# A decoder layer in which 24 matmul operands that fill only part of TensorE's rows are padded with zeros to all 128

## The chip, the cores and the metric

The kernel runs on one core of one Trainium2 chip. The metric is the device time of one launch in microseconds (us), lower is better. A core has TensorE (PE in the profile, with PEld for its loads of stationary weights), VectorE (DVE), ScalarE (ACT), GpSimd (POOL) and SyncE (SP), which here issues the DMA transfers. Each works through its own list of instructions in order; between engines they wait on semaphores.

## The reference, cut to what matters

One layer for 256 tokens of width 2048. The input projection `z = h @ w_in` feeds two mixers, whose outputs go through `w_out`; then come attention over 256 memory tokens, a mixture of 32 experts, and a last norm. Two products matter here. In the RWKV mixer (16 heads of width 64, done in 4 groups of 4 heads) the gate has an inner width of 160, which is 128 + 32:

```python
G_RANK = 160
g = jax.nn.sigmoid(gd) @ g_up            # (256, 160) @ (160, 1024)
...
return (y * g).astype(z.dtype)
```

In the sparse attention (8 heads, 2 key-value groups, queries in 2 tiles of 128 tokens) the compressed branch has `n_cmp = (256 - 32) // 16 + 1 = 15` compressed keys and values:

```python
o_c = jnp.einsum("bqgpc,bcgd->bqgpd", p_c.astype(v_cmp.dtype), v_cmp)   # sum over 15
o = (gb[:, :, 0, :, :, None] * o_c + gb[:, :, 1, :, :, None] * o_s
     + gb[:, :, 2, :, :, None] * o_w)
```

## The kernel before, in words

The work is written out engine by engine, with semaphores by hand; nothing is reordered by a scheduler. The stages follow one another: input projection and RWKV (from the start to about 423 us of the profile), norm of the memory tokens and compression (to about 464 us), sparse attention (464 to 678 us), `w_out`, memory attention, routing, and experts (from about 1020 us to the end).

RWKV and sparse attention are chains of small products with steps on DVE and ACT between them. While PE would wait for such a step it works off *fills*: matmuls of the big projections, 3 for each 128-deep chunk (a high and a low part of each operand), in numbers fixed beforehand by the lists `GAPS` and `GAPS2`. `gap()` and `gap2()` in PE's program emit them; they appear at lines L888, L899 and L906. ACT (L1701) and DVE (L2129) split the weights of later fills into the two parts meanwhile, in calls of `gap()` in their own programs.

**The gate (L1146 to L1156).** For each group `g` PE waits for DVE's `yc`, forms head sums (L975: 8 matmul records of 2 columns), and then computes the gate for two pairs of heads `pi` into one bank: first 128 of the 160 rows (L1151), then the last 32 (L1153). It marks `("g", g)`, runs a fill of 5 chunks (15 matmul records), waits for DVE's `vn` (the square root on ACT at L1776 and DVE's L2297 to L2302 stand before that), and spreads the result (L983). `gup[:, 0, :]` and `gup[0:32, 1, :]` hold the gate weights of one group; SP reloads them per group in `load_up` (L693 to L700). `gds` holds the gate's input, written once by ACT (L1722, L1723) and DVE (L2173, L2174).

**The values (L1231 to L1246).** For each of the 16 pairs of head and token tile (`HT`), `nsa_values(i)` adds into `o` the products of transposed probabilities `t_` with values: 2 or 4 products of 128 rows (L1242), then one of 15 rows for the compressed branch (L1245). `t_` is half of `pT`; ACT copies the transposed probabilities into it (L1849 for the 128-row tiles, L1850 for the 15 rows). `vcmp` holds the 15 compressed values, written by DVE at L2342. After each call PE runs a fill.

All these operands are float32, and a float32 product shows in the trace as two matmul records with a weight load each.

POOL builds constants at the start (clearing, masks, two split pieces of the first weights marked `("first", 0)` and `("first", 2)`), helps in RWKV, and prepares biases for the attention, marked `nsa`, on which DVE waits at L2349. `pool_c` counts POOL's marks in order.

Of the kernel before, what the change touches and what calls it, by code (L numbers as in the profile page):

```python
# [27 lines left out]
P = 128  # L28
T, D = 256, 2048
# [6 lines left out]
NCMP = (T - CMP) // STRIDE + 1  # L36
# [40 lines left out]
def decoder_layer(nc, x_in, mem, ln1_g, w_in, cmp_pos_k, cmp_w1_k, cmp_w2_k, cmp_pos_v, cmp_w1_v,  # L77
# [5 lines left out]
    with ctx:  # L83
        def sem(name):
            return ctx.enter_context(nc.semaphore(name))
# [40 lines left out]
        ident = fixed.take(P)  # L126
# [9 lines left out]
        warm = fixed.take(2)  # L136
        warmed = fixed.take(16)
        start = FIXED
# [9 lines left out]
        masks = r1.take(9, CH)  # L148
# [6 lines left out]
        gds = r1.take(2, T)  # L155
        waup = r1.take(256)
        gup = r1.take(2, 256)
# [48 lines left out]
        vcmp = r2.take(2, P)  # L206
# [3 lines left out]
        pT = r2.take(2, 5, P)  # L210
# [4 lines left out]
        sums = r2.take(2, 4)  # L215
# [125 lines left out]
        bank = [banks[:, i, :] for i in range(8)]  # L341
# [82 lines left out]
        TOKMAJOR = ("vs", "vw", "mv")  # L424
        act_proj = Progress(sem("act_projection_copied"), keys)

        pool_c = Progress(sem("pool_constants"), ["warm", "clear", "ident", ("first", 0), ("first", 2), "masks", "nsa", "sums", "moe"])
        pe_c = Progress(sem("pe_params"), ["ln1", "prm", "gates"])
        dve_c = Progress(sem("dve_params"), ["ln1", "prm", "mixm", "gds", "gates"])
        act_c = Progress(sem("act_params"), ["tm"])  # L430
# [224 lines left out]
        def _(sp):  # L655
# [35 lines left out]
            load(1)  # L691

            def load_up(g):  # L693
                if g:
                    sp.wait_ge(*pe_rw.at(("g", g - 1)))
                cs = slice(g * 256, g * 256 + 256)
                sp.dma_start(waup[0:64, :], rwkv_w_up[0, :, cs]).then_inc(s_up, 16)
                sp.dma_start(waup[64:P, :], rwkv_a_up[0, :, cs]).then_inc(s_up, 16)
                sp.dma_start(gup[:, 0, :], rwkv_g_up[0, 0:P, cs]).then_inc(s_up, 16)
                sp.dma_start(gup[0:32, 1, :], rwkv_g_up[0, P:, cs]).then_inc(s_up, 16)  # L700
# [162 lines left out]
        def _(pe):  # L863
# [94 lines left out]
            for n in range(FIRST):  # L958
                if n:
                    gap()  # L960
                if n == FIRST - 2:
                    pe.wait_ge(*act_proj.at("misc2"))
                    for tt in range(NT):
                        mm = pe.matmul(bank[3][:, 32 * tt:32 * tt + 24], gate_rows[32:56, tt * P:tt * P + P],
                                       ident[32:56, 32:56], start=True, stop=True)
# [20 lines left out]
            for g in range(NGRP):  # L986
# [163 lines left out]
                for pi in range(2):  # L1150
                    pe.matmul(bank[5][:, pi * T:pi * T + T], gup[:, 0, pi * P:pi * P + P], gds[:, 0, :],  # L1151
                              start=True, stop=False)
                    mm = pe.matmul(bank[5][:, pi * T:pi * T + T], gup[0:32, 1, pi * P:pi * P + P], gds[0:32, 1, :],  # L1153
                                   start=False, stop=True)
                mm.then_inc(*pe_rw.mark(("g", g)))
                gap()  # L1156
# [75 lines left out]
            def nsa_values(i):  # L1232
                h, tt = HT[i]
                pe.wait_ge(*act_a.at(("t", i)))
                if i:
                    pe.wait_ge(*act_a.at(("o", i - 1)))
                t_ = pT[:, i % 2]
                o = bank[7][:, 0:P]
                n = 0
                for j in range(2):  # L1240
                    for kt in range(tt + 1):
                        pe.matmul(o, t_[:, 2 * j + kt, :], vsw[:, j, kt, (h // 4) * P:(h // 4) * P + P],  # L1242
                                  start=n == 0, stop=False)
                        n += 1
                pe.matmul(o, t_[0:NCMP, 4, :], vcmp[0:NCMP, h // 4, :], start=False, stop=True)\  # L1245
                  .then_inc(*pe_a.mark(("o", i)))  # L1246

            for i in range(NHT + 2):
# [375 lines left out]
        def _(act):  # L1624
# [200 lines left out]
            for i in range(NHT + 2):  # L1825
                if i < NHT:
                    h, tt = HT[i]
                    nk = P * (tt + 1)
                    act.wait_ge(*dve_a.at(("m", i)))
                    if i >= 2:  # L1830
                        act.wait_ge(*pe_a.at(("t", i - 2)))
                    p_, s_, m_, a_ = pr[:, i % 2], sm[:, i % 2], mxs[:, i % 2], sums[:, i % 2]
                    A(p_[:, 2 * T:2 * T + NCMP], s_[:, 2 * T:2 * T + NCMP], ACT.Exp, bias=m_[:, 0:1], scale=SC)
                    for j in range(2):
                        ins = A(p_[:, j * T:j * T + nk], s_[:, j * T:j * T + nk], ACT.Exp, bias=m_[:, 1 + j:2 + j],
                                scale=SC, accum_out=a_[:, 1 + j:2 + j])
                    ins.then_inc(*act_a.mark(("e", i)))
                    if i == NHT - 1:
                        ready(ACT.Sqrt, 1)
                        rwkv_outputs_hi(0)  # L1840
                    gap2()
                if 0 < i <= NHT:
                    h, tt = HT[i - 1]
                    nk = P * (tt + 1)
                    act.wait_ge(*pe_a.at(("t", i - 1)))
                    if i >= 3:
                        act.wait_ge(*pe_a.at(("o", i - 3)))
                    t_ = pT[:, (i - 1) % 2]
                    nc.scalar.copy(flat(t_[:, 0:4]).rearrange("p (a b) -> p a b", a=2)[:, :, 0:nk], b2(5)[:, :, 0:nk])  # L1849
                    nc.scalar.copy(t_[0:NCMP, 4, :], bank[6][0:NCMP, 0:P]).then_inc(*act_a.mark(("t", i - 1)))  # L1850
                    if i == NHT:
                        rwkv_outputs_hi(1).then_inc(src_hi, 1)
                    gap2()
                if i > 1:
                    h, tt = HT[i - 2]
                    act.wait_ge(*pe_a.at(("o", i - 2)))
                    nc.scalar.copy(ya[:, tt, h * P:h * P + P], bank[7][:, 0:P]).then_inc(*act_a.mark(("o", i - 2)))
                    act.wait_ge(*act_a.at(("o", i - 2)))
                    if i > 2:
                        act.wait_ge(squared, i - 2)  # L1860
                    A(junk, ya[:, tt, h * P:h * P + P], ACT.Square, accum_out=rms_p[:, tt, h:h + 1])\
                        .then_inc(squared, 1)
                    gap2()
# [208 lines left out]
        def _(dve):  # L2072
# [264 lines left out]
            dve.wait_ge(*act_a.at("th"))  # L2337
            link(V.scalar_tensor_tensor(out=hcv, in0=hc3v, scalar=1.0, in1=hcv, op0=ALU.add, op1=ALU.mult))
            V.tensor_scalar(hcv, hcv, 0.5, None, ALU.mult).then_inc(*dve_a.mark("gelu"))
            dve.wait_ge(*pe_a.at("kv"))  # L2340
            V.tensor_copy(kcmp[:, 0:2 * NCMP], bank[3][:, 0:2 * NCMP])
            V.tensor_copy(flat(vcmp)[0:NCMP], bank[3][0:NCMP, P:3 * P]).then_inc(*dve_a.mark("kcmp"))  # L2342
# [3 lines left out]
            gap2()  # L2346

            SC = HD ** -0.5
            dve.wait_ge(*pool_c.at("nsa"))  # L2349
            for i in range(NHT + 2):  # L2350
                if i < NHT:
                    h, tt = HT[i]
# [400 lines left out]
        def _(pool):  # L2753
# [12 lines left out]
            link(select(ident, ALU.not_equal, 0, [[-1, P]], 1, fill=1.0))  # L2766
            G_.memset(zer.bitcast(F32), 0.0)
            G_.memset(zraw, 0.0).then_inc(*pool_c.mark("ident"))

            strict, prev, lower = wide[:, 0:2], wide[:, 2:8], wide[:, 8]  # L2770
            bds = {}
# [72 lines left out]
            ins.then_inc(*pool_a.mark("blk"))  # L2844

            pool.wait_ge(*dve_rw.at(("out", NGRP - 1)))
            for tt in range(NT):
                link(G_.memset(biasw[:, tt, :], 0.0))
                link(select(biasw[:, tt, :], ALU.is_ge, tt * P, [[-1, T]], 1, fill=BIG))
            G_.tensor_copy(biasw[:, 0, 0:1], biasw[:, 0, 0:1]).then_inc(*pool_c.mark("nsa"))  # L2850


            pool.wait_ge(pe_loop, NLT)
# [76 lines left out]
```

## Time and profile before

| | |
|---|---|
| device time, median of 3 runs | 1504.18 us (1502.48 to 1507.22) |
| span of the profiled execution, first to last instruction | 1500.7 us |
| median over that span | 3.5 us |
| PE busy | 1441.7 us (96%) |
| DVE, ACT, POOL busy | 728.9, 508.2, 138.9 us |
| chain of work that ended last | PE 90%, DMA 4%, DVE 2%, issue 2%, ACT 1% |
| TensorE clock granted, mean over the span | 0.988 |

The profile is of one execution, whose time outside the span is not shown apart. PE's busy time counts a matmul from its start to its modelled end, and matmuls overlap, so how long PE takes for a stretch is read from the starts. The chain names the work that ended last at each step, followed back from the end. The granted clock is a share of 2.4 GHz; its two levels are 1.0 and 0.5.

### The profile page before, as it was taken

Reading aid. Unit: us, or ns where it says so; the run is one execution under the profiler, and the core shown is the slowest. Engines: PE = TensorE matmul, PEld = TensorE weight load, DVE = VectorE, ACT = ScalarE, POOL = GpSimd, SP = SyncE. Lnnn points to the kernel's source line nnn. Section 1 sums busy time; section 2 is a strip of 40 time slices with the busy share of each in tenths; the row PEclk is TensorE's granted clock in tenths of the full one; section 3 lists DMA queues with packets and bytes.
Section 4 is the critical chain, followed back from the end, with each engine's and each line's share of the span. In section 5 each row is a group of like instructions: output and inputs, shape, how many; then the busy total and the mean of one; then the engine's idle time right before and its main releaser. Section 6 shows DMA issues by size and latency. Waiting matters only on the chain.

```text
span 1500.7 us, 27556 instructions
## 1 busy us (share of the span) xinstructions
PE 1441.7 (96%) x11917; PEld 1099.9 (73%) x11917; DVE 728.9 (49%) x1286; ACT 508.2 (34%) x876; POOL 138.9 (9%) x267
## 2 busy tenths in 40 slices
PE   7999999999999999999999999999999999989996
PEld 7998989989899999998879997875333333333332
DVE  4583946648347554555455334554333233223325
ACT  5543434325246454554444334432110110101003
POOL 7010010201110000000000000011212011110100
PEclk9999999999999999999999999999999999999998
DMA  8551332524275454445655515686999999999995
GB/s 247 170 169 59 121 115 69 166 66 153 74 233 181 152 169 138 144 159 181 222 168 168 169 55 186 230 340 249 379 421 421 421 421 421 421 421 422 421 412 220
DMA packets 161359, 351.01 MB, mean 234 GB/s; under 512 B 13824, under 2 KB 111706, under 8 KB 138330
## 3 DMA queue, kind: packets, MB, share of 16 engines
q1 hardware_dynamic: 161242, 349.30, 63.1%
q8 instruction: 91, 1.49, 0.4%
q14 instruction: 26, 0.21, 0.0%
HBM read 347.18 MB, written 2.10 MB: 233 GB/s over the span
## 4 chain that ended last, share of the span: by engine, by line
PE 90%; DMA 4%; DVE 2%; issue 2%; ACT 1%; SPq 0%; POOL 0%; DVEq 0%; POOLq 0%; ACTq 0%
PE banks L906 23%; PE banks L1439 14%; PE banks L1279 11%; PE banks L899 8%; PE banks L1475 7%; PE banks L1299 6%; PE banks L1517 4%; DMA expert_unit<-in_moe_w_down_dram 4%; PE banks L1067 1%; PE banks L926 1%; PE banks L1410 1%; PE banks L1324 1%; PE banks L1347 1%; PE banks L1050 1%; PE banks L1242 1%
## 5 line engine op out<-in xcount | busy, mean ns | idle before, releaser
L1439 PE MATMUL banks<-expert_unit,pair_entries 128*64 128x512 f32 x1024 | 242.7, 619 | 21.9 <-issue 21.1
L906 PE MATMUL banks<-hidden_lo_chunks,piece 128*128 128x256 f32 x928 | 263.3, 284 | 0.0
L1701 ACT CAST piece<-arena_fixed 128x1024 fp32r<-128x1024 f32 (+1 forms) x158 | 161.4, 1034 | 189.0 <-PE banks L906 148.1
L2129 DVE TENSOR_TENSOR piece<-arena_fixed,piece 128x1024 fp32r<-128x1024 f32 (+1 forms) x158 | 188.6, 1217 | 55.9 <-ACT piece L1701 55.4
L1439 PEld LDWEIGHTS banks<-expert_unit,pair_entries 128*64 128x64 f32 x1024 | 73.4, 141 | 162.5 <-issue 162.5
L906 PE MATMUL banks<-hidden_hi_low_chunks,piece 128*128 128x256 f32 x928 | 180.6, 293 | 0.0
L906 PE MATMUL banks<-hidden_hi_high_chunks,piece 128*128 128x256 f32 x928 | 179.3, 291 | 0.6 <-DVE hidden_lo_chunks L2112 0.6
L906 PEld LDWEIGHTS banks<-hidden_lo_chunks,piece 128*128 128x128 f32 x928 | 178.6, 192 | 0.0
L2395 DVE TENSOR_TENSOR loop_split<-arena_fixed,loop_split 128x2048 fp32r<-128x2048 f32 x48 | 107.9, 2288 | 110.8 <-ACT loop_split L1865 110.8
L906 PEld LDWEIGHTS banks<-hidden_hi_low_chunks,piece 128*128 128x128 f32 x928 | 145.3, 193 | 7.0 <-issue 3.8
L906 PEld LDWEIGHTS banks<-hidden_hi_high_chunks,piece 128*128 128x128 f32 x928 | 144.5, 192 | 7.1 <-issue 3.3
L2654 DVE TENSOR_TENSOR arena_phases<-arena_phases,banks 128x512 f32<-128x512 f32 x128 | 81.7, 680 | 136.6 <-PE banks L1517 136.6
L1279 PE MATMUL banks<-loop_split,act_over_concat 128*128 128x512 f32 x384 | 128.9, 390 | 2.4 <-issue 2.4
L1865 ACT CAST loop_split<-arena_fixed 128x2048 fp32r<-128x2048 f32 x48 | 89.8, 1929 | 87.2 <-PE banks L1279 58.8
L1995 ACT CAST down_hi_lo<-banks 128x512 fp32r<-128x512 f32 x64 | 37.5, 585 | 236.4 <-PE banks L1517 138.8
L1475 PE MATMUL banks<-expert_unit,hidden_turned 128*64 128x512 f32 x512 | 114.0, 594 | 1.6 <-DMA expert_unit<-in_moe_w_down_dram 1.6
L2646 DVE TENSOR_TENSOR down_hi_lo<-banks,down_hi_lo 128x512 fp32r<-128x512 f32 x64 | 44.1, 689 | 100.1 <-ACT down_hi_lo L1995 100.1
L1299 PE MATMUL banks<-act_over_concat,loop_split 128*128 128x256 f32 x512 | 92.3, 283 | 0.0
L899 PE MATMUL banks<-piece,hidden_lo_chunks 128*128 128x256 f32 x320 | 90.5, 283 | 0.0
L1475 PEld LDWEIGHTS banks<-expert_unit,hidden_turned 128*64 128x64 f32 x512 | 37.6, 137 | 72.0 <-issue 72.0
L1279 PE MATMUL banks<-loop_split,act_over_hT 128*128 128x512 f32 x256 | 89.3, 389 | 0.0
L1279 PEld LDWEIGHTS banks<-loop_split,act_over_concat 128*128 128x128 f32 x384 | 72.0, 188 | 17.6 <-issue 2.8
(406 smaller groups left out, 2079.1 us busy)
## 6 DMA issues: line engine op xcount, KB each, us to landing
expert_unit<-in_moe_w_gate_dram SPq DMA_DIRECT2D x60, 1024.0 KB, 22.5
expert_unit<-in_moe_w_up_dram SPq DMA_DIRECT2D x60, 1024.0 KB, 24.8
expert_unit<-in_moe_w_down_dram SPq DMA_DIRECT2D x52, 1024.0 KB, 22.4
arena_fixed<-in_w_in_dram SPq DMA_DIRECT2D x22, 2048.0 KB, 9.0
arena_fixed<-in_wk_mem_dram SPq DMA_DIRECT2D x8, 2048.0 KB, 9.1
arena_fixed<-in_wv_mem_dram SPq DMA_DIRECT2D x8, 2048.0 KB, 8.0
arena_fixed<-in_w_out_dram SPq DMA_DIRECT2D x8, 2048.0 KB, 8.0
arena_fixed<-in_wq_mem_dram SPq DMA_DIRECT2D x8, 2048.0 KB, 8.0
```

Source lines behind the costliest of these rows:

```text
L899: mm = pe.matmul(b[:, half * UC:half * UC + UC], hidden_x(x_, c)[:, half * P:half * P + P], w(w_)[:, k % 4, :], start=False, stop=r == 2 * ...
L906: mm = pe.matmul(b[:, half * T:half * T + T], w(w_)[:, k % 8, :], hidden_x(x_, c), start=c + t == 0 and n > 0, stop=c == NC - 1 and t == 2 ...
L1279: mm = pe.matmul(b, src(x_, cc)[:, half * P:half * P + P], lspl[2 * s + h][:, y_, c * WC:c * WC + WC], start=s + h + c + k == 0, stop=end)
L1299: mm = pe.matmul(b, lspl[2 * s + h][:, y_, at:at + P], src(x_, NC // 2 * h + c), start=h + c + k == 0, stop=h == 1 and c == NC // 2 - 1 an ...
L1439: mm = pe.matmul(bank[b][o, :].rearrange("p (g n) -> p g n", g=2), hs_pair[:, c, o], gate_up_unit(i(e))[:, :, c % (NC // 2), :], start=c = ...
L1475: mm = pe.matmul(bank[4 + q][o, :], tTs[:, turn, f, o], down_unit(i(e))[:, f, q * 512:q * 512 + 512], start=f == 0, stop=f == 1)
L1517: mm = pe.matmul(bank[b][:, :], Gt[:, turn, f % 2, :], osp[q % 2][:, half, :], start=half == 0, stop=half == 1)
L1701: nc.scalar.copy(piece_half(p, 0), raw_piece(p)).then_inc(piece_hi, 1)
L1865: nc.scalar.copy(lspl[2 * s + h][:, 0, :], slot(s)[:, h * HU:h * HU + HU]).then_inc(loop_hi, 1)
L2129: V.tensor_tensor(piece_half(p, 1), raw_piece(p), piece_half(p, 0).bitcast(F32), ALU.subtract)\
L2395: V.tensor_tensor(sl[:, 1, :], slot(s)[:, r:r + HU], sl[:, 0, :].bitcast(F32), ALU.subtract)\
L2654: return TT(xs, xs, bank[b][:, :], ALU.add)
```

## The change

The 32-row and 15-row operands get 128 rows whose additional rows are zero, and the two matmuls use all rows. The rows are cleared once by POOL: `gup[:, 1, :]` and `gds[:, 1, :]` near the start, `vcmp` after the last RWKV group, and plane 4 of both halves of `pT` after the compression's matmuls (mark `h`, the new mark `padded`). Later writes touch only the first 32 or 15 rows, so the zeros stay. Three waits order this: SP's first `load_up` waits for `("first", 0)`, DVE's wait for `nsa` moves ahead of the copies into `kcmp` and `vcmp`, and ACT waits for `padded` before its first copy into `pT`.

```diff
@@ SP
             def load_up(g):
-                if g:
-                    sp.wait_ge(*pe_rw.at(("g", g - 1)))
+                sp.wait_ge(*(pe_rw.at(("g", g - 1)) if g else pool_c.at(("first", 0))))
@@ PE
-                    mm = pe.matmul(bank[5][:, pi * T:pi * T + T], gup[0:32, 1, pi * P:pi * P + P], gds[0:32, 1, :],
+                    mm = pe.matmul(bank[5][:, pi * T:pi * T + T], gup[:, 1, pi * P:pi * P + P], gds[:, 1, :],
                                    start=False, stop=True)
@@ PE
-                pe.matmul(o, t_[0:NCMP, 4, :], vcmp[0:NCMP, h // 4, :], start=False, stop=True)\
+                pe.matmul(o, t_[:, 4, :], vcmp[:, h // 4, :], start=False, stop=True)\
                   .then_inc(*pe_a.mark(("o", i)))
@@ ACT
                         act.wait_ge(*pe_a.at(("o", i - 3)))
+                    if i == 1:
+                        act.wait_ge(*pool_c.at("padded"))
@@ DVE
+            dve.wait_ge(*pool_c.at("nsa"))
             dve.wait_ge(*pe_a.at("kv"))
             V.tensor_copy(kcmp[:, 0:2 * NCMP], bank[3][:, 0:2 * NCMP])
...
-            dve.wait_ge(*pool_c.at("nsa"))
             for i in range(NHT + 2):
@@ POOL
             G_.memset(zraw, 0.0).then_inc(*pool_c.mark("ident"))
+            G_.memset(gup[:, 1, :], 0.0)
+            G_.memset(gds[:, 1, :], 0.0)
...
             pool.wait_ge(*dve_rw.at(("out", NGRP - 1)))
+            G_.memset(vcmp, 0.0)
             for tt in range(NT):
...
             G_.tensor_copy(biasw[:, 0, 0:1], biasw[:, 0, 0:1]).then_inc(*pool_c.mark("nsa"))
+            pool.wait_ge(*pe_a.at("h"))
+            G_.memset(pT[:, :, 4, :], 0.0).then_inc(*pool_c.mark("padded"))
```

PE's list keeps every instruction at its place. On POOL, after the stages of RWKV, two clearing instructions join the list. Before (arena_phases is the memory area in which biases, `vcmp` and `pT` lie):

```order
L2842 TENSOR_TENSOR compress_blocks<-arena_phases,arena_fixed 128x15x16 x4
L2848 MEMSET arena_phases 128x256 [waits dve_rwkv]
L2759 AFFINE_SELECT arena_phases<-arena_phases 128x256 [waits pool_self]
L2848 MEMSET arena_phases 128x256 [waits pool_self]
L2759 AFFINE_SELECT arena_phases<-arena_phases 128x256 [waits pool_self]
L2850 COPY arena_phases<-arena_phases 128x1 [waits pool_self]
L2854 MEMSET arena_phases 128x256 [waits pe_loop]
```

and now, on the same engine at the same place:

```order
L2845 TENSOR_TENSOR compress_blocks<-arena_phases,arena_fixed 128x15x16 x4
L2850 MEMSET arena_phases 128x256 [waits dve_rwkv]
L2852 MEMSET arena_phases 128x256
L2760 AFFINE_SELECT arena_phases<-arena_phases 128x256 [waits pool_self]
L2852 MEMSET arena_phases 128x256 [waits pool_self]
L2760 AFFINE_SELECT arena_phases<-arena_phases 128x256 [waits pool_self]
L2854 COPY arena_phases<-arena_phases 128x1 [waits pool_self]
L2856 MEMSET arena_phases 128x2x128 [waits pe_nsa]
L2860 MEMSET arena_phases 128x256 [waits pe_loop]
```

`vcmp` is cleared first in this block (L2850), and the clearing of `pT` (L2856) stands last, behind a wait for PE. On ACT, before, at the first copy of transposed probabilities:

```order
L1663 COPY arena_phases<-banks 128x512 [waits piece_read]
L1849 COPY arena_phases<-banks 128x2x128 [waits pe_nsa]
L1850 COPY arena_phases<-banks 15x128
L1701 CAST piece_58<-arena_fixed 128x1024 [waits piece_read]
L1833 ACTIVATE arena_phases<-arena_phases 128x15 [waits pe_nsa,dve_nsa]
```

and now:

```order
L1662 COPY arena_phases<-banks 128x512 [waits piece_read]
L1850 COPY arena_phases<-banks 128x2x128 [waits pool_constants,pe_nsa]
L1851 COPY arena_phases<-banks 15x128
L1700 CAST piece_58<-arena_fixed 128x1024 [waits piece_read]
L1832 ACTIVATE arena_phases<-arena_phases 128x15 [waits pe_nsa,dve_nsa]
```

The copy into `pT` now waits for POOL as well, and everything behind it on ACT with it.

## Rows read from the trace of the kernel before

**Rows 1.** The page: busy us (share of the span) and instructions by engine.

```profile
PE 1441.7 (96%) x11917; PEld 1099.9 (73%) x11917; DVE 728.9 (49%) x1286; ACT 508.2 (34%) x876; POOL 138.9 (9%) x267
```

**Rows 2.** Stretches: length, busy of PE, PEld, DVE, ACT, POOL, clock, DMA share, GB/s.

```profile
464.00:678.00 214.00, 214.00 (x1723) 208.45 (x1723) 119.55 (x255) 108.27 (x236) 0.00 (x0) 1.00 0.46 148
1100.00:1480.00 380.00, 357.33 (x1580) 140.48 (x1581) 122.03 (x241) 43.81 (x82) 48.26 (x97) 0.97 1.01 418
```

**Rows 3.** Timeline of PE, first gate: start us, us, line, operation, count, [idle before].

```profile
148.57 0.68 PE L1151 MATMUL banks<-arena_phases 128*128 128x256 f32 x2
149.18 0.69 PE L1153 MATMUL banks<-arena_phases 32*128 32x256 f32 x2
...
150.43 0.69 PE L1153 MATMUL banks<-arena_phases 32*128 32x256 f32 x2
151.05 0.50 PE L906 MATMUL banks<-hidden_hi_low_chunks,piece 128*128 128x256 f32 x2
...
153.09 0.66 PE L983 MATMUL banks<-arena_fixed,arena_phases 128*128 128x128 f32 x4
```

**Rows 4.** Timeline of PEld, one 32-row load of the first gate.

```profile
149.18 0.29 PEld L1153 LDWEIGHTS banks<-arena_phases 32*128 32x128 f32 x2 [0.33 <-issue]
```

**Rows 5.** Timeline of PE, attention: a call of the values, then one of the scores.

```profile
500.28 1.05 PE L1242 MATMUL banks<-arena_phases 128*128 128x128 f32 x8
501.26 0.48 PE L1245 MATMUL banks<-arena_phases 15*128 15x128 f32 x2
501.68 0.50 PE L906 MATMUL banks<-hidden_hi_low_chunks,piece 128*128 128x256 f32 x2
...
505.37 0.61 PE L1213 MATMUL banks<-arena_phases 128*128 128x128 f32 x4
505.81 0.29 PE L1216 MATMUL banks<-arena_phases 128*128 128x15 f32 x2
```

**Rows 6.** Timeline of PE, earlier scores: products of 256 columns in a row.

```profile
491.68 1.03 PE L1213 MATMUL banks<-arena_phases 128*128 128x256 f32 x4
492.54 0.29 PE L1216 MATMUL banks<-arena_phases 128*128 128x15 f32 x2
```

**Rows 7.** Instructions by line and form: busy us, mean ns.

```profile
L1153 PE MATMUL banks<-arena_phases 32*128 32x256 f32 x16 | 5.6, 426 | 0.0
L1151 PE MATMUL banks<-arena_phases 128*128 128x256 f32 x16 | 5.5, 426 | 0.0
```

**Rows 8.** Waits of PEld from 90 to 425 us: total, times, longest.

```profile
PEld banks L983 <- DVE arena_phases L2302: 0.4, 2, 0.2
```

**Rows 9.** Stretches as in Rows 2: head sums and gate twice, fills behind gates twice.

```profile
147.65:151.05 3.40, 3.40 (x16) 2.07 (x16) 0.00 (x0) 0.29 (x1) 0.00 (x0) 1.00 0.00 0
235.54:238.94 3.40, 3.40 (x16) 2.07 (x17) 1.08 (x1) 0.00 (x0) 0.00 (x0) 1.00 0.00 0
238.94:242.20 3.26, 3.26 (x16) 3.26 (x16) 0.80 (x3) 1.19 (x3) 0.00 (x0) 0.52 0.31 88
416.38:419.60 3.22, 3.22 (x16) 3.22 (x16) 1.84 (x4) 0.21 (x1) 0.00 (x0) 0.53 0.02 5
```

**Rows 10.** Timelines of POOL, PE, ACT and SP at the new clearings and waits.

```profile
11.41 1.04 POOL L2782 CAST piece<-arena_fixed 128x1024 fp32r<-128x1024 f32 x1 [0.52 <-DMA arena_fixed<-in_w_in_dram]
12.53 2.36 POOL L2783 TENSOR_TENSOR piece<-arena_fixed,piece 128x1024 fp32r<-128x1024 f32 x1
...
15.74 2.03 SPq L697 DMA_DIRECT2D arena_phases<-in_rwkv_w_up_dram  x1
...
423.40 0.31 POOL L2848 MEMSET arena_phases<- 128x256 f32 x1 [8.62 <-DVE arena_fixed L2310]
...
454.12 1.95 PE L1171 MATMUL banks<-compress_v_weights,compress_blocks 128*32 128x128 f32 x64
...
477.18 0.36 ACT L1849 COPY arena_phases<-banks 128x256 f32<-128x256 f32 x1
```

**Rows 11.** Waits of the DMA queue on SP: the transfers after memory attention.

```profile
SPq L754 <- PE banks L1347: 47.0, 1, 47.0
```

More of the change, by code:

```diff
@@ L425, in decoder_layer @@
         act_proj = Progress(sem("act_projection_copied"), keys)
-        pool_c = Progress(sem("pool_constants"), ["warm", "clear", "ident", ("first", 0), ("first", 2), "masks", "nsa", "sums", "moe"])
+        pool_c = Progress(sem("pool_constants"), ["warm", "clear", "ident", ("first", 0), ("first", 2), "masks", "nsa", "padded", "sums", "moe"])
         pe_c = Progress(sem("pe_params"), ["ln1", "prm", "gates"])
```

## The prediction

> **What bounds the kernel now.** I read the page first. PE is busy for 1441.7 us, 96% of the span [rows 1], so the question in each stage is what else could set its end. The stretches answer that. In sparse attention, from 464 to 678 us, PE is busy in all of 214.00 us, DVE in 119.55 and ACT in 108.27, and the DMA engines in 46% [rows 2]: PE's own list is the bound there, and a microsecond less on it ends the stage a microsecond earlier. In the expert stage, from 1100 to 1480 us, the DMA engines are full (share 1.01, 418 GB/s) [rows 2], so nothing that makes PE faster there would count. But the transfers before that stage are set off by PE: SP waits 47.0 us for the last product of memory attention before it issues what follows [rows 11]. What is saved before about 900 us therefore moves the weight stream too, and arrives at the end. Both edits lie before 680 us.
>
> **The gate, per call.** Read the starts, not the durations. The four pairs of records start at 148.57, 149.18, (one left out) and 150.43, and the first fill at 151.05 [rows 3]: 2.48 us for 8 records, 0.62 per pair. Products of the same float32 type and 256 columns that all use 128 rows start at 491.68 and are over with at 492.54, 4 records, 0.215 each [rows 6]; 8 would take 1.72 us. So 0.76 us of each gate goes to something else. Where it goes shows on PEld: before the 32-row load it is idle for 0.33 us and waits for nothing that the profile names [rows 4]; the load and its product start together (149.18 in both), so the load was not done ahead. There are four passages between 128 and 32 rows per gate (into and out of each of two L1153), which gives 0.19 us each. With all operands at 128 rows I take each passage to cost nothing.
>
> Not all of 0.76 us arrives. The last passage comes after the result that DVE waits for, and in two of the four groups PE then waits 0.2 us for DVE's L2302 before L983 (0.4 us, 2 times) [rows 8]. What PE gains after the gate's last product would lengthen that wait. I count 0.76 - 0.19 = 0.57 us per group, 4 x 0.57 = **2.3 us**; bounds 0 and 4 x 0.76 = 3.0.
>
> **The values, per call.** 8 records of 128 rows and the 2 of 15 rows take from 500.28 to 501.68, 1.40 us [rows 5]. Undisturbed, 4 records of 128 columns take from 505.37 to 505.81, 0.11 each [rows 5]; 10 would take 1.10. The two passages cost 0.30 us, and each of the 16 calls has both: **4.8 us**. L1216 shows that 15 *columns* are not the cause: these follow L1213 without a gap. No wait of PE lies in this stage and DVE and ACT are half idle [rows 2], so I let all of it arrive. The bound below is 0.
>
> What a padded product costs is not in this trace; the nearest rows are the 128-row neighbours L1151 and L1242 in the same bank, and they are the lower end; the upper end is today's cost. I take the lower end, since only the row count would still differ from them, and it no longer does.
>
> The Trainium skill, page "TensorE: Matmul & The Clock Gate", section "Why this matters for your kernels", says that a single matmul of K=32 takes the same time as one of K=128. By that rule taken alone the edit gives 0 in place of 7.1 us; the mean durations of L1153 and L1151 are indeed equal (426 ns both) [rows 7], but the starts are not those of equal neighbours (0.62 us per pair against 0.43).
>
> **The clock.** Behind the second and the fourth gate the fills run at a granted clock of 0.52 and 0.53 [rows 9], that is mostly at 1.2 GHz, and take 3.26 and 3.22 us up to L983; behind the first they take 151.05 to 153.09, 2.04 us [rows 3]. That is 1.2 us of each drop on PE; 1.3 with the slower start behind L983, by my estimate from the same records. Ahead of each gate and in it PE does 3.40 us of head sums and gate without a fill, alike where the clock fell afterwards and where it did not (235.54 and 147.65) [rows 9]. It is thus a matter of chance in each execution, and this one had two drops. The padded gate makes the stretch 0.76 us shorter and denser, which speaks for fewer drops. Bounds: two drops fewer, 2.6 us gained; two more, 2.6 lost. I take one fewer, **1.3 us**, since other executions need not have had two.
>
> **What is added.** POOL's four clearings are of 256 columns like L2848, 0.31 us [rows 10]. The first two stand ahead of the split of the first weights, where POOL is idle for 0.52 us until the transfer lands [rows 10]: two back to back take at most 0.62, so at most 0.1 us of delay is left; I put it at 0. SP's first `load_up` is issued at 15.74 us [rows 10]; what it now waits for, the split that begins at 11.41 with L2782 and ends with L2783 at 12.53 + 2.36 = 14.89 [rows 10], is over by then even 0.1 us later, and the transfers behind it in the queue keep their time: 0. `vcmp` and the biases are cleared right after the RWKV group that ended at 423.40; DVE's copies into `kcmp` stand behind the compression's matmuls, which end at 454.12 + 1.95 = 456.07 [rows 10], 30 us later: 0, and DVE has nothing queued that this delays. The same 456.07 releases the clearing of `pT`; with 0.31 us it is done near 456.5. ACT needs it at 477.18 [rows 10]. Behind that copy stand ACT's splits for the fills and the copy that PE's values wait for; without the cover of 20 us they would all shift by the delay. Again 0.
>
> **Sum.** 2.3 + 4.8 + 1.3 = 8.4 us. The profiled execution has a span of 1500.7 us and the median lies 3.5 us above it; the terms are differences in one execution, so I take them from the median: 1504.2 - 8.4 = **1495.8 us**. Its own bounds: 4.8 + 3.0 + 2.6 = 10.4 gives 1493.8; without the clock's share, 7.1 gives 1497.1.
>
> **Rivals.**
> - *The rows don't matter.* The idle 0.33 us could belong to these loads for another reason, such as accumulating in one bank behind a float32 product, and stay. For it: equal durations [rows 7]. Against it: L1242 accumulates in the same bank record after record without the gap, and the gap also stands on the way back. Time: no change, 1504.2. Chance 0.12.
> - *The clock takes it back.* The passages go, but the changed spacing brings a drop in all four gates: 8.4 - 1.3 - 2.6 = 4.5 us remain, 1499.7. For it: alike stretches with both outcomes [rows 9]. Against it: no stretch gets sparser. Chance 0.10.
> - *Slower: ACT waits for POOL.* Place: ACT's first copy into `pT` at 477.18. POOL's clearing must come after PE's mark `h` and stands behind everything else in POOL's list. From the moment that it ends after 477.18, each microsecond costs one, since the values, the splits behind them and so the fills all wait. 13 us late, at 490, the kernel would be 4.6 us slower: 1508.8. Against it: POOL has nothing else between the biases and `h`, and `h` is 20 us early [rows 10]. Chance 0.05 with anything else on this side.
>
> **How the numbers follow.** The forecast has 0.73. About 0.3% (4.5 us) is what a measurement of this kernel can tell from no change. Faster by more: the forecast's 0.73 less a little for its scatter, plus half of the clock's case, which lies on the bound: 0.74. Within: 0.12, the other half of 0.10 and that scatter: 0.21. Slower: 0.05. The range goes from 1492.5 (all terms at their upper bounds, and one more microsecond for the scatter of a median) to 1501.0 (the clock's case and the same microsecond); left out are "the rows don't matter" and the slower side, 0.17.
>
> **What would show it.** In the changed profile the pair starts in a gate lie 0.43 us apart instead of 0.62, the gate's 8 records take 1.72 us instead of 2.48, a call of 8 + 2 records takes 1.10 us up to the fill instead of 1.40, and the loads of the padded products have no idle time before them. PE stays busy throughout 464 to 678 us, and that stage is 4.8 us shorter. The first expert weights are issued earlier by about as much as the attention ends earlier. I am wrong if the spacing stays, if PE waits in the attention stage, if ACT's first copy names POOL as what it waited for, or if the stages before 900 us are shorter but the end is not.

## The result, and the profile after

The changed kernel takes **1492.38 us** (median; 1490.13 to 1493.47) against 1504.18 us: 11.8 us less, ratio 0.9914 with an interval of 0.9901 to 0.9926. It is faster, as forecast, but by more: 1495.8 was predicted, with 1492.5 as the lower end of the range. The profiled executions differ by nearly the same amount: spans of 1500.7 and 1489.4 us, 11.3 apart.

The code between the first and the last edit of PE's program moved up by one line: L1151, L1153, L983 and L1242, L1245 are now L1150, L1152, L982 and L1241, L1244. The page of after, columns as in [rows 1]:

```profile
PE 1426.6 (96%) x11917; PEld 1095.2 (74%) x11917; DVE 729.0 (49%) x1286; ACT 508.1 (34%) x876; POOL 139.5 (9%) x271
```

PE's busy time fell by 15.1 us, its number of instructions not at all; POOL has four more, the clearings.

**The gate.** Timeline of PE in the first gate, to be laid beside [rows 3]:

```profile
148.26 0.68 PE L1150 MATMUL banks<-arena_phases 128*128 128x256 f32 x2
148.78 0.60 PE L1152 MATMUL banks<-arena_phases 128*128 128x256 f32 x2
149.21 0.59 PE L1150 MATMUL banks<-arena_phases 128*128 128x256 f32 x2
149.65 0.59 PE L1152 MATMUL banks<-arena_phases 128*128 128x256 f32 x2
149.89 0.58 PE L905 MATMUL banks<-hidden_hi_low_chunks,piece 128*128 128x256 f32 x2
150.31 0.28 PE L905 MATMUL banks<-hidden_lo_chunks,piece 128*128 128x256 f32 x1
...
152.21 0.66 PE L982 MATMUL banks<-arena_fixed,arena_phases 128*128 128x128 f32 x4 [0.18 <-DVE arena_phases L2303]
```

and PEld's loads for it, against [rows 4]:

```profile
148.56 0.41 PEld L1152 LDWEIGHTS banks<-arena_phases 128*128 128x128 f32 x2
149.00 0.40 PEld L1150 LDWEIGHTS banks<-arena_phases 128*128 128x128 f32 x2
149.43 0.41 PEld L1152 LDWEIGHTS banks<-arena_phases 128*128 128x128 f32 x2
```

After the first, the pairs start 0.43 us apart instead of 0.62. The idle 0.33 us is gone, and each load of the lower three pairs starts 0.21 or 0.22 us ahead of its product (148.56 against 148.78), where the 32-row load started with it. From the gate's start to L982 it is 3.95 us, before 4.52: 0.57 less, because PE waits 0.18 us for DVE at the end. The second group has no such wait: from its head sums to L982 it takes 4.52 us (234.49 to 239.01). The kernel before in another execution (`before_again`), in which no drop of the clock lies at this gate, takes 5.29 us there, so 0.77 us arrives in this group:

```profile
237.55 1.05 PE L975 MATMUL banks<-arena_fixed,arena_phases 128*128 128x2 f32 x8
...
242.84 0.60 PE L983 MATMUL banks<-arena_fixed,arena_phases 128*128 128x128 f32 x4
```

Three groups with 0.57 us and one with 0.77 make 2.5 us for the gates.

**The values.** Timeline of PE, a call with 8 + 2 records as in [rows 5]:

```profile
494.20 1.05 PE L1241 MATMUL banks<-arena_phases 128*128 128x128 f32 x8
495.09 0.39 PE L1244 MATMUL banks<-arena_phases 128*128 128x128 f32 x2
495.23 0.48 PE L905 MATMUL banks<-hidden_hi_low_chunks,piece 128*128 128x256 f32 x2
```

1.03 us up to the fill instead of 1.40. The stage, from the first score to the last norm product L926 (now L925), is 218.9 us (460.0 to 678.9), before 224.8 (465.8 to 690.6). Both lines in both kernels, before first (count, durations in ns, first and last start):

```profile
L1213 PE MATMUL banks<-arena_phases x64: 272/326/381, 465.8 to 654.0; 128*128 128x128 f32 x32, 128*128 128x256 f32 x32
L926 PE MATMUL banks<-norm_diagonals,arena_phases x96: 271/275/377, 446.6 to 690.6; 128*128 128x128 f32 x96
L1212 PE MATMUL banks<-arena_phases x64: 272/338/382, 460.0 to 643.5; 128*128 128x128 f32 x32, 128*128 128x256 f32 x32
L925 PE MATMUL banks<-norm_diagonals,arena_phases x96: 271/275/377, 440.8 to 678.9; 128*128 128x128 f32 x96
```

**The clock.** Stretches of after (length, busy time of PE, PEld, DVE, ACT, POOL, clock, DMA share, GB/s): head sums and gate of the second group, then the fills behind it, which in [rows 9] ran at 0.52; then the two stages of [rows 2], a few us earlier:

```profile
234.49:237.04 2.55, 2.55 (x17) 2.36 (x17) 1.08 (x1) 0.00 (x0) 0.00 (x0) 1.00 0.00 0
237.04:239.01 1.97, 1.97 (x17) 1.94 (x16) 0.80 (x3) 0.68 (x2) 0.00 (x0) 1.00 0.11 15
...
458.00:666.00 208.00, 208.00 (x1725) 206.31 (x1723) 119.57 (x255) 108.22 (x235) 0.00 (x0) 1.00 0.48 153
1088.00:1470.00 382.00, 356.57 (x1588) 141.17 (x1587) 122.88 (x241) 44.45 (x84) 48.88 (x98) 0.98 1.01 416
```

No gate of this execution is followed by a drop. From the head sums to L982 the second group takes 4.52 us, in the profiled execution of before, with its drop, 6.66. The attention stage is still bounded by PE, the expert stage by transfers.

**What was added.** POOL, SP and ACT at the places of [rows 10]:

```profile
11.72 1.04 POOL L2785 CAST piece<-arena_fixed 128x1024 fp32r<-128x1024 f32 x1 [0.32 <-DMA arena_fixed<-in_w_in_dram]
...
450.42 0.31 POOL L2856 MEMSET arena_phases<- 128x256 f32 x1 [29.85 <-PE banks L1170]
```

```profile
16.07 1.88 SPq L696 DMA_DIRECT2D arena_phases<-in_rwkv_w_up_dram  x1
```

```profile
471.52 0.37 ACT L1850 COPY arena_phases<-banks 128x256 f32<-128x256 f32 x1
```

POOL still waits for the transfer ahead of its split, 0.32 us instead of 0.52. `pT` is cleared 21 us before ACT needs it, and ACT's copy has no wait in brackets.

### The profile page after: what moved, and what is told of

Read it like the earlier page. It is cut to its first block, busy times and chain, and to the rows that moved or that the text cites. A ratio compares the mean times of both kernels' runs of the same rounds, so it can differ in the third digit from the quotient of the medians.

```text
span 1489.4 us, 27561 instructions
## 1 busy us (share of the span) xinstructions
PE 1426.6 (96%) x11917; PEld 1095.2 (74%) x11917; DVE 729.0 (49%) x1286; ACT 508.1 (34%) x876; POOL 139.5 (9%) x271
## 4 chain that ended last, share of the span: by engine, by line
PE 87%; DMA 6%; DVE 3%; issue 2%; ACT 1%; SPq 1%; POOL 0%; DVEq 0%; POOLq 0%; ACTq 0%
PE banks L905 22%; PE banks L1438 13%; PE banks L1278 11%; PE banks L898 8%; PE banks L1298 6%; PE banks L1474 6%; DMA expert_unit<-in_moe_w_down_dram 5%; PE banks L1516 3%; PE banks L1066 1%; PE banks L925 1%; PE banks L1409 1%; PE banks L1323 1%; PE banks L1346 1%; PE banks L1049 1%; PE banks L1241 1%
## 5 line engine op out<-in xcount | busy, mean ns | idle before, releaser
L1438 PE MATMUL banks<-expert_unit,pair_entries 128*64 128x512 f32 x1024 | 239.5, 612 | 23.2 <-issue 22.4
```

Of the source, the lines that this page charges most:

```text
L1438: mm = pe.matmul(bank[b][o, :].rearrange("p (g n) -> p g n", g=2), hs_pair[:, c, o], gate_up_unit(i(e))[:, :, c % (NC // 2), :], start=c = ...
```

## The experiments

Drops of the clock are told by where the trace's granted clock leaves 1.0. Lengths "to memory" are from the first product of L1050 to the first of L899, in which all four gates lie; lengths of attention are from the first score to the last L926, as above.

**One edit alone, and none.** The clearings and waits stay in all three; the products go back to 32 or 15 rows. In `gate_only`:

```diff
-pe.matmul(o, t_[:, 4, :], vcmp[:, h // 4, :], start=False, stop=True)
+pe.matmul(o, t_[0:NCMP, 4, :], vcmp[0:NCMP, h // 4, :], start=False, stop=True)
```

> The changed kernel, but the values' last product goes back to 15 rows (clearings and waits stay). Theory (each passage of PE between 128-row and fewer-row products costs time, and the sparser gate lets the clock fall): the gate's 8 records take 1.63 us up to the first fill as in the changed kernel, no clock drop behind a gate, a values call of 8 + 2 records takes 1.40 us again; the time falls by the gates' 2.3 us and by what the clock drops cost, 1.4 to 1.6 us each and 0 to 2 in an execution of the kernel before: 2.3 to 5.4 us faster, 1499 to 1502. Rival (the gain is the values' alone): no change, 1504. Rival (clearings or waits did it): 12 us faster.

In `values_only`:

```diff
-gup[:, 1, pi * P:pi * P + P], gds[:, 1, :],
+gup[0:32, 1, pi * P:pi * P + P], gds[0:32, 1, :],
```

> The changed kernel, but the gate's second product goes back to 32 rows. Theory: a values call takes 1.03 us up to the fill instead of 1.40, 16 x 0.37 = 5.9 us faster, 1498.3; the gate's 8 records take 2.48 us, and the clock falls behind some gates (0 to 4 of them), since the head sums and the gate are as sparse as before. Rival (the clock's drops only move by chance): as likely no drop here as in the changed kernel. Rival (clearings or waits did it): 12 us faster.

In `clear_only` both:

> All clearings and all new waits of the change, but both products on 32 and 15 rows as before. Theory: the clearings lie in idle time of POOL and the waits are over when reached: the time of the kernel before within 1 us, gate 2.48 us, values 1.40 us. Rival (they cost something, hidden by the gain): up to 1 us slower. Rival (they did it): 12 us faster.

Measured beside the kernel before (1503.21): `gate_only` 1498.54 us, ratio 0.996 (0.9945 to 0.9975); `values_only` 1498.56, 0.9971 (0.9959 to 0.9982); `clear_only` 1503.21, 0.9994 (0.9982 to 1.0007). The additions show no cost (the interval goes to 1.1 us slower). By the traces the two gains lie where they should: attention is 218.8 us long in `values_only` and 224.9 in `gate_only`, and the pairs in the gate start 0.43 us apart in `gate_only` and 0.60 to 0.63 in `values_only`. The halves together make 9.3 us, fewer than the whole change's 11.8, which is taken up again below.

**Half of the passages.** The kernel before, with the second pair's 32-row product ahead of its 128-row one, so that the two 32-row products are neighbours:

```diff
+for half in ((0, 1) if pi == 0 else (1, 0)):
+    rows = slice(0, P) if half == 0 else slice(0, 32)
+    mm = pe.matmul(bank[5][:, pi * T:pi * T + T], gup[rows, half, pi * P:pi * P + P],
+                   gds[rows, half, :], start=half == pi, stop=half != pi)
```

> The kernel before with nothing padded; the second pair of heads computes its 32 rows first and its 128 rows last, so each gate has 2 passages between row counts instead of 4, with the same products. Theory: 2 x 0.19 us less, the gate's 8 records take 2.10 us instead of 2.48; 4 x 0.38 = 1.5 us faster, up to 3 more if the clock no longer falls: 1499.7 to 1502.7. Rival (each 32-row product itself is slow, by its row count): 2.48 us, no change.

Timeline of PE, first gate; the four groups of records stand in one row here:

```profile
148.43 2.36 PE L1153 MATMUL banks<-arena_phases 128*128 128x256 f32 x8
150.44 0.58 PE L906 MATMUL banks<-hidden_hi_low_chunks,piece 128*128 128x256 f32 x2
150.86 0.28 PE L906 MATMUL banks<-hidden_lo_chunks,piece 128*128 128x256 f32 x1
...
152.76 0.66 PE L983 MATMUL banks<-arena_fixed,arena_phases 128*128 128x128 f32 x4 [0.19 <-DVE arena_phases L2302]
```

The first fill starts 2.01 us after the gate, against 2.48 before and 1.63 with padding. That hides a shift at the first fill, which starts earlier behind a 128-row product than behind a passage. At the third fill record it is 2.43 us, against 2.05 after (150.31 - 148.26) and 2.83 before ([rows 3] gives the gate's start), where that record is

```profile
151.40 0.28 PE L906 MATMUL banks<-hidden_lo_chunks,piece 128*128 128x256 f32 x1
```

Four passages cost 0.78 us, two 0.38: 0.19 us each, with no row padded. So it is the passage that costs, not the 32-row product. The time, 1502.73 us, ratio 0.9995 (0.9984 to 1.0007), does not show the 1.5 us. Less than that can arrive: in the first group L983 comes 4.33 us after the gate's start, against 4.52 before, only 0.19 less, since PE waits 0.19 us for DVE (152.76). The profiled execution had three drops. The mean of the 11 executions, 1502.55 us, lies 1.0 us below the mean of the kernel before in the last table of this section, uncertain by 0.9.

**How many rows.** The gate at 64 and at 96 rows (values at 15), the values at 32 and at 64 (gate at 32):

```diff
-gup[:, 1, pi * P:pi * P + P], gds[:, 1, :],
+gup[0:64, 1, pi * P:pi * P + P], gds[0:64, 1, :],
```

> Only the gate is padded, and only to 64 rows. Theory (a passage costs between any two different row counts): 2.48 us for the gate's 8 records as with 32 rows. Rival (only row counts of 32 or fewer are slow): 1.63 us as with 128.

> Only the gate is padded, to 96 rows. If any row count under 128 makes a passage, 2.48 us; if what counts is a part of the array of 32 or 64 rows, which 96 rows do not fit into, 1.63 us as with 128. The trace so far can't tell these apart.

> Only the values are padded, from 15 to 32 rows. Theory (passages between row counts): a call of 8 + 2 records takes 1.40 us up to the fill, as with 15 rows. Rival (15 rows are slow since they don't fill a block of 32 rows): 1.03 us.

> The compressed values' product padded to 64 rows, the gate back at 32. Theory (64 rows still make a passage on either side, as they did in the gate, where 64 rows stayed at 0.62 us per pair and 96 rows came to 0.43): the call of 8 + 2 records takes 1.40 us up to the fill as with 15 rows, and the kernel is as before, 1501 to 1507 us. Rival (the price goes with the number of rows missing): the call comes out between 1.40 and 1.03 us, near 1.2, and the stage 3 us shorter.

The first gate with 64 rows, PE and one load of PEld:

```profile
150.12 0.68 PE L1150 MATMUL banks<-arena_phases 128*128 128x256 f32 x2
150.73 0.70 PE L1152 MATMUL banks<-arena_phases 64*128 64x256 f32 x2
151.35 0.70 PE L1150 MATMUL banks<-arena_phases 128*128 128x256 f32 x2
```

```profile
150.73 0.29 PEld L1152 LDWEIGHTS banks<-arena_phases 64*128 64x128 f32 x2 [0.33 <-issue]
```

and with 96 rows:

```profile
151.46 0.60 PE L1152 MATMUL banks<-arena_phases 96*128 96x256 f32 x2
151.90 0.60 PE L1150 MATMUL banks<-arena_phases 128*128 128x256 f32 x2
152.33 0.60 PE L1152 MATMUL banks<-arena_phases 96*128 96x256 f32 x2
```

```profile
151.25 0.41 PEld L1152 LDWEIGHTS banks<-arena_phases 96*128 96x128 f32 x2
```

With 64 rows the starts stay 0.62 us apart and the idle 0.33 us stays; with 96 they are 0.43 apart and it is gone. In the gate padding to 64 rows buys nothing, padding to 96 as much as to 128. The values at 64 rows, a call of 4 + 2 records, PE:

```profile
486.89 0.61 PE L1241 MATMUL banks<-arena_phases 128*128 128x128 f32 x4
487.43 0.48 PE L1244 MATMUL banks<-arena_phases 64*128 64x128 f32 x2
487.84 0.51 PE L905 MATMUL banks<-hidden_hi_low_chunks,piece 128*128 128x256 f32 x2
```

0.95 us up to the fill. With 32 rows it is 0.95 as well (489.62 to 490.57), after the change 0.59 (481.33 to 481.92), and attention is 224.9 us long with 32 and with 64 rows. Single times, 1502.73, 1500.77, 1504.12 and 1505.17 us, say little beside that. The price has two levels and does not go with the number of missing rows (96 rows were tried in the gate alone). The Trainium skill, page "TensorEngine Tiling (Array Packing)", section "Key Properties", says that a change of the tiling mode drains TensorE. If operands of up to 32 and up to 64 rows are modes of their own and 96 is none, the runs agree, at 0.19 us for each change; that they are modes no run shows.

**Where the clock falls.** The changed kernel with the head sums done twice (8 more records of 2 columns in each group), and with the padded gate done twice (8 more of 256 columns):

```diff
                 head_sums(6, tC)
+                head_sums(6, tC)
```

> The changed kernel with the head sums ahead of the gate done twice (the same result): 8 more records of 2 columns, 0.92 us per gate, 3.7 us in all, and no passage. It makes the stretch without fills 3.5 us, longer than the 3.4 us of the kernel before. Theory (the clock falls since the stretch of head sums and gate is sparse): drops come back behind some gates, 3.7 us slower than the changed kernel plus 1.4 us per drop, 1496 to 1500. Rival (the passages themselves made the clock fall): no drop, 1496.

```diff
+                for _ in range(2):
                     for pi in range(2):
```

> The changed kernel with the whole padded gate computed twice in each group: 8 more 128-row records of 256 columns, all with the same operands and the same result. The stretch without a fill grows by 4 x 0.43 = 1.72 us, from 3.27 to about 5.0 us, but what is added keeps the spacing of 0.43 us per pair. Theory (the granted clock falls where the stream of records gets sparse, as it did in three of four gates with doubled head sums): no drop at the gates, 4 x 1.72 = 6.9 us slower than the changed kernel, 1499.3 us, with executions as close together as those of the changed kernel. Rival (the clock falls because the stretch without a fill is long): drops at most of the gates, each 1.3 to 1.5 us, so 1503 to 1505 us, and a wide scatter as with the doubled head sums.

Stretches in the second group of `sums_twice`, the head sums and then the gate:

```profile
237.95:239.76 1.81, 1.81 (x17) 1.81 (x17) 1.08 (x1) 0.00 (x0) 0.00 (x0) 1.00 0.00 0
239.76:242.59 2.83, 2.83 (x11) 2.27 (x10) 0.00 (x0) 0.00 (x0) 0.00 (x0) 0.57 0.00 0
```

and of `gate_twice`, head sums and gate, then the fills:

```profile
238.58:242.85 4.27, 4.27 (x24) 3.86 (x25) 1.08 (x1) 0.00 (x0) 0.00 (x0) 1.00 0.00 0
242.85:244.83 1.98, 1.98 (x17) 1.95 (x16) 0.80 (x3) 0.68 (x2) 0.00 (x0) 1.00 0.09 19
```

Doubled sums bring a drop in three of four padded gates, the doubled gate in none, though its stretch without a fill is 0.87 us longer than that of the kernel before (4.27 against 3.40 [rows 9]). PE is never idle in either. So the length of the stretch alone does not bring the drop, and the clock falls without any passage, too. What PE did ahead of these drops were 16 records of 2 columns and then the gate; with 8 such records and 16 of 256 columns there was none. Each is the trace of one execution. Times: `sums_twice` 1501.38 (1494.92 to 1506.58), ratio 0.998 (0.996 to 1.0); `gate_twice` 1500.61 (1497.12 to 1502.97), 0.9981 (0.9968 to 0.9993), between the theory's 1499.3 and the rival's 1503. Its profiled execution had drops near 113 and 383 us, away from the gates, which the theory had not counted. The close times that the theory expected did not come: they spread over 5.9 us, those of the changed kernel over 3.3.

**Both kernels once more.**

> The kernel before once more, for another look at where the granted clock falls. If a drop at an unpadded gate is a matter of chance (7 in 24 gates so far), one or two of the four gates show one; none would not be surprising (0.25), all four would be (under 0.01). Time as before, 1501 to 1507 us.

> The changed kernel once more, for another look at where the granted clock falls. Theory: no drop at the four padded gates (0 of 12 so far). If padded gates fell as often as unpadded ones, at least one of four would show a drop with a chance of 0.75. Time 1490 to 1495 us.

1500.81 and 1488.69 us. Neither shows a drop at a gate; the kernel before has one near 114 us, ahead of the first gate. Over all traces but that of the doubled sums, a drop came at 9 of 36 gates with 32 or 64 rows (in 5 of 9 executions) and at none of 28 with 96 or 128 (0 of 7). The lengths to memory sort themselves by that (the reordered and the doubled gate are left out):

| gate | drops in this stretch | length to memory, us |
|---|---|---|
| 32 or 64 rows | one near 113 | 321.4, 321.4, 321.7, 321.8 |
| 32 rows | two at gates (before) | 322.6 |
| 32 rows | one near 113, one at a gate | 323.3 |
| 32 rows | one near 113, two at gates | 325.3, 325.5 |
| 96 rows | one near 113 | 319.1 |
| 128 rows | none | 316.8, 317.2, 317.2, 317.3, 317.4 |

At equal drops (first row and fifth) the padding gives 2.3 to 2.7 us. A drop near 113 costs 1.9 (319.1 - 317.2), one at a gate 1.7 to 1.9 (323.3 and 325.4, less the 321.6 of the first row; of the two drops behind the 325.4 the later one lasts longer than the others).

**The whole and its halves side by side**, to see whether what the starts leave unexplained is there. The kernels are those above, timed in one series.

> The changed kernel, timed beside its two halves. Fixed by the starts of the traces: 2.3 us in the four gates and 6.0 us in the attention stage, the same in every trace, 8.3 us. Theory A (the rest of the 11.8 us is the granted clock: padded gates keep it, unpadded ones lose 1.5 to 2 us at one gate in four or five): 8.3 plus 1.5 to 3.5, that is 10 to 12 us faster than the kernel before of the same runs. Theory B (the rest was scatter of the few executions timed at first): 8.3 us faster, within 1 us.

> The changed kernel with the values' product back at 15 rows, timed beside the whole change. Theory A: 2.3 us by the starts and the whole of the clock's share, 1.5 to 3.5: 4 to 6 us faster than the kernel before. Theory B: 2.3 us faster, within 1 us.

> The changed kernel with the gate back at 32 rows, timed beside the whole change. Both theories: 6.0 us faster than the kernel before, within 1 us, since the attention stage has no drop of the clock in any trace and the gates are as before. A gain of 4 us would say that something outside both places takes part of it back; the two halves together would then also fall short of the whole change.

Beside the kernel before (1504.22): the whole 1493.03, ratio 0.9926 (0.9911 to 0.9941); the gate alone 1498.91, 0.9968 (0.9955 to 0.9981); the values alone 1499.80, 0.9972 (0.9958 to 0.9985). The whole is 11.2 us faster and the gate 5.3: theory A in both. B's 8.3 and 2.3 us lie outside the intervals (8.9 to 13.4 and 2.9 to 6.8), though the 1 us that it allowed itself reaches into both. The values' 4.4 is short of 6.0, but 6.0 is within the interval (2.3 to 6.3). All executions of these kernels together:

| kernel | executions | mean, us | below before | mean granted clock |
|---|---|---|---|---|
| before | 72 | 1503.55 | | 0.9891 |
| clearings and waits only | 11 | 1503.18 | 0.4 | 0.9895 |
| gate only | 14 | 1498.79 | 4.8 | 0.9914 |
| values only | 21 | 1499.55 | 4.0 | 0.9880 |
| whole change | 12 | 1492.30 | 11.3 | 0.9910 |

A line fitted through all timed executions, one level for each kernel, gives 0.9 us for 0.001 of the mean clock. Brought to the same clock, the gate is worth 2.7 us, the values 5.0 and the whole 9.6, each within 0.9. That is nearer than the plain means to what the starts in the traces give, 2.5, 5.9 and together 8.4, but the last two still lie just outside. The line is a fit: the mean clock also counts drops in the expert stage, where the transfers are the bound.

The mean clock goes with the gate. Over the 26 executions of the two kernels of this table whose gate is padded it is 0.9912, over the 104 of the three others 0.9889, each within 0.0004. In both series that timed the two sorts side by side it is higher with the padded gate (0.9912 against 0.9892, and 0.9913 against 0.9883).

## Why the prediction was right and wrong

- **The bound, and what is passed on: right.** Both places lie where PE sets the time. The last norm product L926 starts 11.7 us earlier, and the end of the span 11.3: the expert weights moved along. The wait of SP's queue for memory attention kept its length [rows 11], so that the transfers are still set off by PE:

```profile
SPq L753 <- PE banks L1346: 47.0, 1, 47.0
```

- **The gate: right, to 0.2 us.** 0.19 us a passage is what the reordered gate measures, and in three groups 0.57 of 0.76 us arrives, since PE waits for DVE's `vn` as forecast (before: a wait of PEld [rows 8]). The second group has no wait and passes on 0.77, so it is 2.5 us and not 2.3. Waits of PE after, total, times, longest:

```profile
PE banks L982 <- DVE arena_phases L2303: 0.6, 3, 0.2
```

- **The values: the first step that failed, in size.** "The two passages cost 0.30 us" gave 16 x 0.30 = 4.8 us; measured is 16 x 0.37 = 5.9. I took both ends of the sum at the start of the fill: 1.40 us for the narrow call, and 10 x 0.11 = 1.10 us, a full record's spacing behind the last record, for the padded one. The padded call's fill starts 0.07 us sooner, 0.14 us behind the start of the last pair and not 0.22. The rest of the price of the narrow call stands behind the fill's start. Fills of before behind [rows 5], then the third fill record of after:

```profile
502.01 0.28 PE L906 MATMUL banks<-hidden_lo_chunks,piece 128*128 128x256 f32 x1
502.13 0.40 PE L906 MATMUL banks<-hidden_hi_low_chunks,piece 128*128 128x256 f32 x2
502.37 0.28 PE L906 MATMUL banks<-hidden_lo_chunks,piece 128*128 128x256 f32 x1
...
495.55 0.28 PE L905 MATMUL banks<-hidden_lo_chunks,piece 128*128 128x256 f32 x1
```

  Undisturbed, a third record comes 0.24 us after its first (502.13 to 502.37); behind the narrow product it takes 0.33 (501.68 to 502.01). Up to that record the padded call takes 1.35 us, about 10 x 0.11 + 0.24, and the narrow one 1.73. So the padded records cost what was forecast, and the narrow call costs 0.37 to 0.38 us more and not 0.30. The trace of before had this in the lines that follow [rows 5]. Since the 4.8 also stood as the upper bound of its term, the range's lower end was 1.1 us too high.
- **The clock: right in kind, the second step that failed in size.** "One drop fewer, 1.3 us" was the guess. The profiled pair shows two fewer, the upper bound, at 2.6: the length to memory falls from 322.6 to 317.2, 5.4 us, and less 2.5 for the gate 2.9 is left, 1.45 a drop. I priced a drop by the fills up to L983 and a little behind it; the table of lengths gives 1.7 to 1.9 in other executions. Padded gates had no drop at all in 28. On the mean of many executions the whole change has 2.9 us beyond the 8.4 of the starts. By the line 1.7 of these are the clock (0.0019 at 0.9 us); the other 1.2 stay open.
- **The sum for the profiled pair**: 0.3 at the start, 2.5, 2.9 and 5.9 make 11.6, less 0.4 given back behind the last L926: 11.2 of 11.3 us. Against the 8.4 of the forecast that is 1.1 more in the values, 1.6 more in the clock and 0.2 more in the gates. The 0.3 at the start is luck: no padded product runs before 148 us, and the first L1050 lies anywhere from 99.8 to 101.4 us in the traces.
- **The range.** By its own working its ends are 1493.8 - 1 = 1492.8 and 1499.7 + 1 = 1500.7 us, not 1492.5 and 1501.0. The measured 1492.38 lies below either lower end; with 5.9 as the upper bound of the values it would have lain inside.
- **The additions at 0: right** (`clear_only` 0.9994). SP's first `load_up` goes out 0.33 us later (16.07 against 15.74), POOL's split 0.31 later, which is scatter: in `before_again`, which adds nothing, they stand at 16.37 and 11.82. No stage starts later for it: the first L1050 is at 100.4, before at 100.7.
- **The rivals.** "The rows don't matter" fell with the spacing of 0.43. The rule beside it, from the Trainium skill, page "TensorE: Matmul & The Clock Gate", section "Why this matters for your kernels", that one product of K=32 takes as long as one of K=128, would have given 0; the starts give 8.4 us. The reordered gate shows why both can hold: the time lies between the products. "The clock takes it back" went the other way. "ACT waits for POOL" had 21 us of cover.

**What stays open.** No kernel tried was faster than the changed one. Why the halves sum to 9.7 (4.4 + 5.3) or 8.8 us (means) and the whole is 11.2: the values alone have the lowest mean clock of the five, though their edit touches no place where a drop was seen. And which drops the padded gate spares. That the mean clock is higher with it, the 26 executions against 104 show. That the gates' own drops make the difference, 0 of 7 traced executions against 5 of 9 speaks for and no more: the drop near 113 us, ahead of the first gate, sorts itself the same way (2 of these 7, 7 of these 9).

## What to carry to other kernels

Look at the starts of neighbours: where a product of 64 rows or fewer stands between products of 128 rows and PE is the bound, each passage is worth some 0.19 us here, and zero rows remove it (96 were enough in the gate); a reordering that makes two narrow products neighbours removes half of the passages. Price what stands behind the edit too, the first product after it, and let no term's best guess be its bound. The granted clock can move with such an edit, here by 1.7 to 2.9 us beside 2.5 us in the gates themselves: read it from several executions.

## What the runs showed of the hardware that I had not expected

Rows come in two levels. 32 and 64 rows in the gate, and 15, 32 and 64 in the values, cost the same (0.62 us a pair; 0.95 us for 4 + 2 records); 96 rows, tried in the gate, cost what 128 do (0.43).

The clock also falls near 113 us, ahead of the first gate, behind a pause of PE that no releaser explains. PE in `clear_only` and the stretch behind the pause, then the whole change of the last series:

```profile
112.37 0.33 PE L1049 MATMUL banks<-arena_phases 64*64 64x64 f32 x4 [2.38 <-issue]
```

```profile
113.00:118.00 5.00, 5.00 (x123) 4.78 (x126) 1.64 (x3) 1.88 (x4) 0.88 (x1) 0.68 0.02 5
```

```profile
111.47 0.33 PE L1050 MATMUL banks<-arena_phases 64*64 64x64 f32 x4 [1.24 <-issue]
```

The same pause was 1.8 to 2.4 us long in ten traces, and the clock fell behind it in nine; it was 1.2 to 1.6 in seven, and the clock fell in one. It varies from execution to execution of the same program (1.60 us in `before`, 1.83 in `before_again`), and at 1.9 us a drop it can be one source of the 10 us between the kernel before's fastest and slowest execution (1498.5 to 1508.3). What makes the pause was not tried.
